# Plain fp32 weights and rows, in two column halves of the array, for the 64-token stages of an eight-core decoder trunk

## The diff under test

The items from su on (WHOLE) are no longer split. TensorE multiplies the items as they landed, in fp32, with the 64 rows in fp32 as stationary columns. Of two neighbouring parts of the contraction, one writes rows 0 to 63 of the bank and the other rows 64 to 127 (side), each from its own 64 columns of the array; the fold afterwards adds the two. The splits of these items on ScalarE, VectorE and GpSimd are gone, and with them those of the rows (hT2, gT, aT2). A slot comes free for the next load when TensorE is done with it, as before; the rooms queries and hidden0 now stay in use as slots to the end.

```diff
-POOL_PIECES = [(N_ITEMS - 2, 3), (N_ITEMS - 1, 1)]
+WHOLE = FIRST["su"]
...
-ROOM = {"own": (FIRST["k"] - 1, 10), "queries": (9.5, FIRST["su"]), "inputs0": (FIRST["ao"] - 1, 23),
+ROOM = {"own": (FIRST["k"] - 1, 10), "queries": (9.5, N_ITEMS), "inputs0": (FIRST["ao"] - 1, 23),
         "inputs1": (FIRST["ao"] - 1, 31), "spare": (FIRST["ao"] - 0.5, N_ITEMS), "values": (FIRST["ao"] - 0.5, FIRST["sv"] + 1),
-        "mixed": (FIRST["ao"] - 0.5, FIRST["su"]), "hidden0": (FIRST["sv"] - 1, FIRST["in1"] + 12),
+        "mixed": (FIRST["ao"] - 0.5, FIRST["su"]), "hidden0": (FIRST["sv"] - 1, N_ITEMS),
         "hidden1": (FIRST["sv"] - 1, N_ITEMS)}
...
-SHARED = [*range(FIRST["su"], FIRST["su"] + 6), *range(FIRST["in1"] + 4, N_ITEMS - 2)]
...
-        aT2 = at("aT2", [P, KF, 2, OWN], F32R, base)
+        aT2 = at("aT2", [P, KF, OWN], F32, base)
...
-            pool.wait_ge(hl_done, 2 * KD)
-            nc.gpsimd.tensor_copy(hT2[:, :, :, :].rearrange("p k a t -> p (k a) t"),
-                                  hT[:, :, :, 0:OWN].rearrange("p k a t -> p (k a) t")).then_inc(own_copied, 1)
+            pool.wait_ge(xT_copied, KD // 2)
+            nc.gpsimd.tensor_tensor(h_own[:, :, :], xT[:, :, :],
+                                    nw[:, N_SGU, :].unsqueeze(2).broadcast_to([P, KD, OWN]), ALU.mult)\
+                .then_inc(h_own_ready, 1)
...
-            def share(n):
-
-                if n in SHARED:
-                    pool.wait_ge(w_hi, SPLIT_AT[n] + 1)
-                    nc.gpsimd.tensor_tensor(piece(lo_of(n), 3), piece(raw_of(n), 3), piece(hi_of(n), 3).bitcast(F32),
-                                            ALU.subtract).then_inc(w_lo_pool, 1)
-
-            for n in range(FIRST["su"], FIRST["su"] + 6):
-                share(n)
-                if n == FIRST["su"] + 3:
-
-                    pool.wait_ge(rstd_ready, 1)
-                    for b in (2, 3):
-                        c = slice(b * BLK, (b + 1) * BLK)
-                        nc.gpsimd.tensor_scalar(v[:, c], v[:, c], lncol[:, 0:1], rstd[:, 0:1], ALU.subtract, ALU.mult)\
-                            .then_inc(vc_pool, 1)
+            pool.wait_ge(rstd_ready, 1)
+            for b in (2, 3):
+                c = slice(b * BLK, (b + 1) * BLK)
+                nc.gpsimd.tensor_scalar(v[:, c], v[:, c], lncol[:, 0:1], rstd[:, 0:1], ALU.subtract, ALU.mult)\
+                    .then_inc(vc_pool, 1)
 
...
-                pool.wait_ge(g_done, b + 1)
-                nc.gpsimd.tensor_copy(gT[:, r, 0, :], ug[:, r, :]).then_inc(gh_done, 1)
-                pool.wait_ge(gh_done, b + 1)
-                nc.gpsimd.tensor_tensor(gT[:, r, 1, :], ug[:, r, :], gT[:, r, 0, :].bitcast(F32), ALU.subtract)\
-                    .then_inc(gl_done, 1)
-
-
-            def hidden_parts(j):
-                r = slice(2 * j, 2 * j + 2)
-                a = a2[:, j % 2, :].rearrange("p (e t) -> p e t", t=OWN)
-                pool.wait_ge(a2_done, j + 1)
-                nc.gpsimd.tensor_copy(aT2[:, r, 0, :], a).then_inc(ah2_done, 1)
-                pool.wait_ge(ah2_done, j + 1)
-                nc.gpsimd.tensor_tensor(aT2[:, r, 1, :], a, aT2[:, r, 0, :].bitcast(F32), ALU.subtract)\
-                    .then_inc(al2_done, 1)
-
-            for j in range(CHUNKS):
-                share(FIRST["in1"] + 2 * j + 4)
-                if j >= 1:
-                    hidden_parts(j - 1)
-                share(FIRST["in1"] + 2 * j + 5)
-            for i in range(CHUNKS):
-                share(FIRST["out1"] + i + 4)
-                if i == 0:
-                    hidden_parts(CHUNKS - 1)
-
-            for n, q in POOL_PIECES:
-                pool.wait_ge(w_hi, SPLIT_AT[n] + piece_order(n).index(q) + 1)
-                nc.gpsimd.tensor_tensor(piece(lo_of(n), q), piece(raw_of(n), q), piece(hi_of(n), q).bitcast(F32),
-                                        ALU.subtract).then_inc(w_lo_pool, 1)
...
             def hi(n):

-                if n >= N_ITEMS:
+                if n >= WHOLE:
...
-                c = slice(0, 3 * BLK if n in SHARED else ITEM)
-                nc.vector.tensor_tensor(lo_of(n)[:, c], raw_of(n)[:, c], hi_of(n)[:, c].bitcast(F32), ALU.subtract)\
-                    .then_inc(w_lo, 1)
+                nc.vector.tensor_tensor(lo_of(n), raw_of(n), hi_of(n).bitcast(F32), ALU.subtract).then_inc(w_lo, 1)
...
             residual_own(1)
             dve.wait_ge(xT_done, 2)
-            weighed(wt[:, :, 0:OWN], xT[:, :, :], N_FF1, 0, KD, OWN).then_inc(h2_weighed, 1)
-            dve.wait_ge(h2_hi, 1)
-            nc.vector.tensor_tensor(hT2[:, :, 1, :], wt[:, :, 0:OWN], hT2[:, :, 0, :].bitcast(F32), ALU.subtract)\
-                .then_inc(h2_lo, 1)
-            lo(FIRST["in1"] + 1)
+            weighed(h_own[:, :, :], xT[:, :, :], N_FF1, 0, KD, OWN).then_inc(h_own_ready, 1)
...
-                ge(dve, al2_done, j - 1)
-                nc.vector.tensor_tensor(a2[:, j % 2, :], bank[j % 2][:, P:2 * P], sg2[:, j % 2, :], ALU.mult)\
-                    .then_inc(a2_done, 1)
+                nc.vector.tensor_tensor(aT2[:, 2 * j:2 * j + 2, :].rearrange("p e t -> p (e t)"),
+                                        bank[j % 2][:, P:2 * P], sg2[:, j % 2, :], ALU.mult).then_inc(a2_done, 1)
...
+            def landed(n):
+
+                if not pieced(n):
+                    pe.wait_ge(w_loaded[SLOT[n]], 16 * loads_before(n))
...
-            def own_wide(n, half, out_, lhs):
-                ready(n)
+            def side(e):
+
+                return slice(e * OWN, (e + 1) * OWN)
+
+            def own_wide(n, half, b):
+
+                landed(n)
                 for k in range(4):
                     kk = 4 * half + k
-                    ready_piece(n, k)
-                    nc.tensor.matmul(out_, lhs(kk), piece(lo_of(n), k), start=kk == 0, stop=False)
-                    ins = nc.tensor.matmul(out_, lhs(kk), piece(hi_of(n), k), start=False, stop=kk == KD - 1)
+                    ins = nc.tensor.matmul(bank[b][side(kk % 2), :], h_own[:, kk, :], piece(raw_of(n), k),
+                                           start=kk < 2, stop=kk >= KD - 2)
+                used(ins)
+
+            def own_deep(n, lhs, first, last):
+
+                landed(n)
+                for b in range(2):
+                    for k in range(2):
+                        if pieced(n):
+                            pe.wait_ge(piece_loaded[PIECED.index(n)][2 * k + b], 16)
+                        ins = nc.tensor.matmul(bank[6 + b][side(k), :], lhs(k), piece(raw_of(n), 2 * k + b),
+                                               start=first, stop=last)
+                    if last and b == 0:
+                        ins.then_inc(half_out, 1)
                 used(ins)
...
-                pe.wait_ge(gl_done, i // 2 + 1)
+                pe.wait_ge(g_done, i // 2 + 1)
                 pe.wait_ge(offsets_copied, 2)
-                deep(FIRST["so"] + i, 6, lambda k: (gT[:, k, :, :].rearrange("p a t -> p (a t)"),), 2 * i, i == 0, i == 7)
+                own_deep(FIRST["so"] + i, lambda k: ug[:, 2 * i + k, :], i == 0, i == 7)
```

More of the change, by code:

```diff
@@ L98, in piece_order @@
 def piece_order(n):
-    return (0, 2, 1, 3) if n == N_ITEMS - 1 else (0, 1, 2, 3)
+    return (0, 2, 1, 3) if n >= WHOLE else (0, 1, 2, 3)
 def lo_count(n, q):
@@ L107, in lo_count @@
         before = before[:before.index((n, q)) + 1]
-    return sum(1 for m in range(n + 1) if m not in PIECED) + len([x for x in before if x not in POOL_PIECES])
-ROOM = {"own": (FIRST["k"] - 1, 10), "queries": (9.5, FIRST["su"]), "inputs0": (FIRST["ao"] - 1, 23),
+    return sum(1 for m in range(n + 1) if m not in PIECED) + len(before)
+ROOM = {"own": (FIRST["k"] - 1, 10), "queries": (9.5, N_ITEMS), "inputs0": (FIRST["ao"] - 1, 23),
         "inputs1": (FIRST["ao"] - 1, 31), "spare": (FIRST["ao"] - 0.5, N_ITEMS), "values": (FIRST["ao"] - 0.5, FIRST["sv"] + 1),
-        "mixed": (FIRST["ao"] - 0.5, FIRST["su"]), "hidden0": (FIRST["sv"] - 1, FIRST["in1"] + 12),
+        "mixed": (FIRST["ao"] - 0.5, FIRST["su"]), "hidden0": (FIRST["sv"] - 1, N_ITEMS),
         "hidden1": (FIRST["sv"] - 1, N_ITEMS)}
@@ L257, in build_program @@
         room_at["hidden0"], room_at["hidden1"] = room_at["inputs0"], room_at["inputs1"]
-        assert base + 8 * KF * OWN <= room_at["hidden1"]
-        assert base + 16 * 2 * OWN * (ROOM["hidden0"][1] + 1 - FIRST["in1"]) // 2 >= room_at["hidden0"]
+        assert base + 4 * KF * OWN <= room_at["hidden0"]
         x1 = place("x1", [P, D])
@@ L269, in build_program @@
         top[0] = room_at["queries"] = max(top[0], work - 16 * PAIRS * 2 * P)
-        gT = place("gT", [P, G, 2, OWN], F32R)
+        top[0] += 4 * ITEM
         sum_rows = place("sum_rows", [G + 1, G * OWN])
@@ L284, in build_program @@
         sqs = place("sqs", [P, 2, OWN])
-        hT2 = place("hT2", [P, KD, 2, OWN], F32R)
+        h_own = place("h_own", [P, KD, OWN])
         sg2 = place("sg2", [P, 2, P])
-        a2 = place("a2", [P, 2, P])
```

(62 more changed lines are left out.)

## What the kernel has to compute

```python
def swiglu_ffn(h, w_in, w_out):                 # FFN_HIDDEN 2816
    g, u = jnp.split(h @ w_in, 2, axis=-1)
    return (jax.nn.silu(g) * u) @ w_out

def spatial_gating_mixer(h, w_in, ln_g, ln_b, w_s, b_s, w_out):      # width 2048, 16 groups, chunks of 128
    z = jax.nn.gelu(h @ w_in, approximate=False)
    u, v = jnp.split(z, 2, axis=-1)
    vn = layer_norm(v, ln_g, ln_b)
    mixed = einsum('gts,bcsgd->bctgd', tril(w_s), chunks(vn)) + b_s
    return (u * mixed) @ w_out

x = x + forgetting_attention(rms_norm(x, mixer_norm_w[0]), ...)
x = x + swiglu_ffn(rms_norm(x, ffn_norm_w[0]), ffn_w_in[0], ffn_w_out[0])
x = x + spatial_gating_mixer(rms_norm(x, mixer_norm_w[1]), ...)
x = x + swiglu_ffn(rms_norm(x, ffn_norm_w[1]), ffn_w_in[1], ffn_w_out[1])
return rms_norm(x, final_norm_w)
```

## Where the time went without the edit

| | |
|---|---|
| time, median of 3 runs | 464.13 us (463.21 to 464.29) |
| span of the profiled execution, slowest core (core 2) | 461.0 us |
| spans of the 8 cores | 456.9 to 461.0 us |
| busy: TensorE, VectorE, ScalarE, GpSimd | 89%, 75%, 67%, 36% of the span |
| mean granted TensorE clock, by core | 0.946 to 0.958 |
| read from HBM | 115.75 MB, 252 GB/s over the span |
| the chain that ended last, by engine | PE 55%, POOL 20%, DVE 12%, ACT 5%, DMA 3% |

### One profiled run, no edit

How to read it: one execution, slowest core, us unless ns; L and a number is a source line. 1 busy time by engine, 2 the same in 40 slices (tenths; PEclk the granted TensorE clock), 3 DMA queues, 4 the chain that set the end, 5 groups by cost and what they waited for, 6 DMA issues and landing times.

```text
span 461.0 us, 5095 instructions; the slowest of 8 cores (456.9 to 461.0 us)
## 1 busy us (share of the span) xinstructions
PE 408.8 (89%) x1890; PEld 327.6 (71%) x1890; DVE 344.3 (75%) x325; ACT 308.0 (67%) x334; POOL 163.7 (36%) x106
## 2 busy tenths in 40 slices
PE   5995999999999999999999998599497796969684
PEld 4774778888888877888888876477375675858463
DVE  2559537756676488999988879998487885768795
ACT  4565526767746879877776689496296694858561
POOL 2047000220100000000000023686860399999990
PEclk9997999999999999999999999899798897989997
DMA  7999625921300899999999999999499999889300
GB/s 173 275 319 336 218 106 204 314 92 56 127 1 0 300 318 347 344 347 342 344 343 324 329 341 327 356 338 323 180 285 328 362 316 326 302 287 324 116 0 23
DMA packets 19516, 116.34 MB, mean 252 GB/s; under 512 B 2578, under 2 KB 2979, under 8 KB 6436
## 3 DMA queue, kind: packets, MB, share of 16 engines
q1 hardware_dynamic: 18752, 114.89, 73.6%
q10 hardware_dynamic: 740, 1.12, 0.8%
HBM read 115.75 MB, written 0.26 MB: 252 GB/s over the span
## 4 chain that ended last, share of the span: by engine, by line
PE 55%; POOL 20%; DVE 12%; ACT 5%; DMA 3%; issue 2%; SPq 2%; ACTq 0%; DVEq 0%; POOLq 0%
PE bank L1255 13%; PE bank L1257 13%; PE bank L1256 13%; POOL wl L520 7%; DVE wl L887 4%; DMA raw<-w_v 3%; POOL aT L557 3%; PE bank L1389 3%; ACT wh L592 3%; POOL aT L555 3%; POOL sq L472 2%; PE bank L1410 2%; DVE wl L873 2%; PE bank L1411 2%; PE bank L1382 2%
## 5 line engine op out<-in xcount | busy, mean ns | idle before, releaser
L887 DVE TENSOR_TENSOR wl<-raw,wh 128x2048 fp32r<-128x2048 f32 (+1 forms) x76 | 177.1, 2347 | 40.7 <-ACT wh L592 40.4
L592 ACT ACTIVATE wh<-raw 128x2048 fp32r<-128x2048 f32 x76 | 144.4, 1915 | 42.1 <-PE bank L1257 16.0
L520 POOL TENSOR_TENSOR wl<-raw,wh 128x512 fp32r<-128x512 f32 x26 | 47.8, 1856 | 25.7 <-ACT wh L592 25.7
L1257 PE MATMUL bank<-wh,hT 128*128 128x512 f32 x136 | 53.4, 392 | 0.0
L1256 PE MATMUL bank<-wh,hT 128*128 128x512 f32 x136 | 53.2, 391 | 0.0
L1547 PE MATMUL bank<-wh,hT 128*128 128x512 f32 x120 | 51.7, 431 | 0.0
L1546 PE MATMUL bank<-wl,hT 128*128 128x512 f32 x84 | 37.8, 450 | 11.5 <-POOL wl L520 7.4
L499 POOL CAST hT<-hT 128x1024 fp32r<-128x1024 f32 x1 | 3.0, 3032 | 114.9 <-DVE hT L1079 114.9
L1255 PE MATMUL bank<-wl,hT 128*128 128x512 f32 x92 | 37.0, 402 | 1.8 <-DVE wl L887 1.8
L1546 PEld LDWEIGHTS bank<-wl,hT 128*128 128x128 f32 x84 | 17.6, 210 | 19.0 <-POOL wl L520 9.2
L1257 PEld LDWEIGHTS bank<-wh,hT 128*128 128x128 f32 x136 | 25.5, 188 | 5.8
(11 more groups left out here) (250 smaller groups left out, 959.8 us busy)
## 6 DMA issues: line engine op xcount, KB each, us to landing
raw<-w_in SPq DMA_DIRECT2D x30, 1024.0 KB, 10.4
raw<-w_out SPq DMA_DIRECT2D x15, 1024.0 KB, 12.2
raw<-w_so SPq DMA_DIRECT2D x8, 1024.0 KB, 13.1
raw<-w_sv SPq DMA_DIRECT2D x5, 1024.0 KB, 15.6
raw<-w_su SPq DMA_DIRECT2D x5, 1024.0 KB, 18.8
raw<-w_q SPq DMA_DIRECT2D x4, 1024.0 KB, 24.6
raw<-w_ao SPq DMA_DIRECT2D x4, 1024.0 KB, 5.3
raw_hidden<-w_in SPq DMA_DIRECT2D x4, 1024.0 KB, 7.8
```

Of the source, the lines that this page charges most:

```text
L520: nc.gpsimd.tensor_tensor(piece(lo_of(n), 3), piece(raw_of(n), 3), piece(hi_of(n), 3).bitcast(F32), ALU.subtract).then_inc(w_lo_pool, 1)
L592: nc.scalar.activation(hi_of(n), raw_of(n), ACT.Copy).then_inc(w_hi, 1)
L887: nc.vector.tensor_tensor(lo_of(n)[:, c], raw_of(n)[:, c], hi_of(n)[:, c].bitcast(F32), ALU.subtract)\
L1257: return nc.tensor.matmul(out_, a[1], b[0], start=False, stop=stop)
```

## A guess before measuring

It took unpaused loads and TensorE as level limits, ending near 417 to 420 us; 2 us of products and 9 us of folding and norm give a 431 us span, plus 3 us timed and 3 us allowance: 437 us, range 427 to 453.

## Timing with the edit

Change in run time: -6.7%.

The changed kernel takes 432.38 us (median of 4 runs, 432.08 to 433.71), the kernel before 464.18 us: a ratio of 0.9326, with an interval of 0.9309 to 0.9342. That is 31.8 us less. The profiled execution took 432.65 us and its slowest core, core 0, has a span of 430.8 us.

A forecast was written before the change was run, and what follows sets the result against it.

The forecast's parts named there:

- The loads would end near 417 us if they never pause: Weight loads from 285 us on: 45.44 MB at 345 GB/s take 132 us, ending near 417 us without pauses.
- A product in two halves takes TensorE as long as the two fp32r products: TensorE, per item: four fp32 matmuls take about 1.8 us with both array halves at once, against 1.9 us for split products.
- The second feed-forward starts near 340 us: Start of the second feed-forward: near 340 us, with 3.07 us of gT steps off the gate; before, still waiting at 364 us.
- TensorE and the loads end together near 417 to 420 us: Second feed-forward: 33 items at 1.8 us plus folds take 75 us or so, ending with the loads near 417 to 420 us.
- About 2 us of products and 9 us of folding and norm behind the last landing: Kernel end: after the last landing, about 2 us of products and 9 us of folding and norm, a span near 431 us.
- The two rooms make the loads run on: Load slots: with the two rooms kept, some 13 items can stand loaded, more than TensorE's stops need.
- The allowance of 3 us for an uneven stream and a lower clock: Whole kernel: 3 us added to the forecast for a less even load stream and a lower clock.
- the addition for the timed runs: Whole kernel: timed runs were expected to take 3 us more than the span near 431 us.
- The strongest rival, about 510 us if the halves do not overlap: TensorE from 296 us on: without overlap 49 items at 3.64 us take 178 us, about 510 us total; slower given 0.19.

## Looking back

### Why the prediction was right, and where its sizes were off

The prediction said 437 us, in a range of 427 to 453 us, and faster with a chance of 0.79; the time was 432.4 us.

**The main cause** is that the splits of the last 49 weight items are gone from VectorE, ScalarE and GpSimd. The kernel before without these weight splits, with everything else as it was, took 434.0 us; the changed kernel with them put back took 451.5 us; the kernel before, with them and with the splits of the 64 rows, takes 464. Put back in the changed kernel, the splits worked through an item hardly faster than it was loaded (VectorE 2.62 us and GpSimd's quarter 2.79 us, against 3.08 us a load); in the kernel before, where GpSimd splits rows too, an item took 3.29 us of its chain. So the splits never made up the items that they were behind when the second feed-forward began, and paid for them at the end: the loads were in at 430.5 us and the kernel before ended at 461.0 us of its span. In the changed kernel the bulk of the loads is in at 417 us and the span ends at 430.8. Of the 30.2 us of span, 13.5 came from loads that no longer pause and 16.7 from the shorter work behind them.

**The loads would end near 417 us if they never pause**: the bulk of them did, at 336 to 349 GB/s, and the last stragglers landed by 420 us.

**A product in two halves takes TensorE as long as the two fp32r products**, 1.8 us an item: it took 1.79 us. This rested on the halves working at once, which no trace of before showed. The page "TensorEngine Tiling (Array Packing)" of the Trainium skill, section "Tiling Modes", has it that different tiles can execute weight loads and matmuls in parallel, and "Theoretical Speedup" gives up to 2 times where a dimension is at most 64. This case agrees: with nearly all products on one half a record came every 0.43 us, with both halves every 0.22 us, 2.0 times as fast.

**The second feed-forward starts near 340 us**: its first product started at 335.13 us, since TensorE had no wait at all at the gate (the product of u and the mixed values, ahead of the first output projection). The prediction took only the two row-split steps, 3.07 us, off the gate. But it was the weight splits that had held the gate up: with the weight splits put back and no row splits the first output projection started at 329.10 us, almost as late as before (329.54); with the row splits alone it started at 316.57 us, without a wait, and in the changed kernel at 317.05 us.

**TensorE and the loads end together near 417 to 420 us**: this step missed, without harm to the total. The prediction put 75 us on the second feed-forward, but its own terms, 33 items at 1.8 us and eleven folds at about 1 us, add up to 71 us; without a wait for loads TensorE took 72.0 us from the first of these products to the last. It needed 4.62 us for a block of two items (3.58 and the fold's 1.03), started five microseconds earlier and first waited for a load at about 372 us; from there the loads set its pace. With half the bytes in the last 33 items the kernel took 417.0 us, so the loads hold the end back by 15.4 us, where the prediction had the two limits level.

**About 2 us of products and 9 us of folding and norm behind the last landing**: the folding and norm took 9.2 us. The last load that TensorE waited for let it go on at 415.39 us, and the last three items behind it took 6.2 us, not 2, with their loads landing meanwhile. The wait ended some 2 to 5 us earlier than the forecast landing and the products took 4 us longer. These two misses cancel: it is in part luck that the span came out at 430.8 us, beside the 431 of the sum.

**The two rooms make the loads run on** (places in SBUF that now serve as load slots to the end): named as a support, and it gave nothing. With the rooms given up again the time was 433.4 us. The 10 or 11 slots without them are enough for TensorE's short stops.

**The allowance of 3 us for an uneven stream and a lower clock** was not needed: the granted clock was 1.00 in every stretch read between 275 and 420 us, against 0.83 to 0.85 in several 10 to 20 us stretches before. Of the 4.6 us by which the prediction was too high, this is 3. Another 1.4 us is the addition for the timed runs, 3 us in the prediction and 1.6 us here (432.4 against a span of 430.8).

**The strongest rival, about 510 us if the halves do not overlap**, was the right danger. With nearly all products on one half the kernel took 484.4 us. The rival's term of 49 items at 3.64 us, 178 us, is where most of the difference lies: in the chain of that run the items take 157 us, as an item that follows another on its half takes 3.43 us, and as the last product of each block still ran beside the others, which this rival did not have. The products also began at 291.4 us and not at 296, and TensorE waited for another engine only twice, 1.2 us ahead of the second feed-forward and 1.0 us at the end. Without any overlap the estimate from the same rows is about 500 us.

What the prediction did not see is how the splits of rows and weights meet on GpSimd. Row splits alone cost 1.6 us (434.0 against 432.4) and beside the weight splits 12.3 us (463.8 against 451.5). A round of two items then needs 6.58 us of GpSimd's chain in place of 5.5 us of VectorE's, which over the nine rounds is 9.7 us; where the rest comes from was not shown.

### What to carry to other kernels

Where weights stream once and meet few rows, compare every engine's time per item with the time in which an item lands. A stage that is only a little faster than the loads (2.75 us against 3.08) does not look like the bound by its share, but it can't make up a late start, and all that it is behind is paid at the end.

If only 64 rows meet the weights, two column halves give a plain fp32 product the pace of the two fp32r products (of the weights' high and low parts) that it replaces, 1.79 us for 1 MB of weights, and need no preparation of the weights. The gain is in what the other engines no longer do; with most of the overlap of the halves taken away the same change costs 20 us.

### What the runs showed of the hardware beyond that

Products for the two halves need not be neighbours in the program. A plain fp32 matmul leaves two records. With the halves changing only every eight records, the output projections ran at 0.24 us a record, where 0.22 is full overlap and 0.43 is none, and the timeline shows products of the later item on the free half starting ahead of earlier ones that still waited for their own half. The page "TensorE: Matmul & The Clock Gate" of the Trainium skill, section "Part 3: Packing small matmuls — row/col tiling", has matmuls start strictly in program order. The measurement decides: across the two halves they did not, with matmuls of the later item starting at 361.74, 362.23 and 362.65 us, ahead of the earlier item's at 362.17, 362.60 and 363.03 us. How far ahead this can reach was not measured; blocks of sixteen records closed by a fold took 5.35 us, where full overlap is 3.58 and none about 7.0, so about four records of each item met the other's.

A subtraction of 128x512 on GpSimd took 1.22 to 1.25 us in some records of the kernel before and 2.79 us in the run with the weight splits put back, where VectorE's subtraction of 128x1536 ran beside it. That one took 2.62 us there and 2.14 us on average in the kernel before, where the two lay beside each other only a part of the time.
